# A decoder block on eight cores: another ring slot for one head's key weights, and another engine for its rotary tables

**Trace summary.** How to read it: one execution, slowest core, us unless ns; L and a number is a source line. 1 busy time by engine, 2 the same in 40 slices (tenths; PEclk the granted TensorE clock), 3 DMA queues, 4 the chain that set the end, 5 groups by cost and what they waited for, 6 DMA issues and landing times.

```text
span 1892.9 us, 26670 instructions; the slowest of 8 cores (1884.1 to 1892.9 us)
## 1 busy us (share of the span) xinstructions
PE 1677.1 (89%) x10088; PEld 917.0 (48%) x10088; DVE 669.1 (35%) x1138; ACT 456.7 (24%) x751; POOL 316.4 (17%) x402
## 2 busy tenths in 40 slices
PE   0227789988769999999999999999999999999997
PEld 0006675444337767754444444444444444444476
DVE  1384465799862143153541111111111101111254
ACT  1223355466512212241430000000000000001232
POOL 1455111333342232220000000000000000001010
PEclk9758899999889999999999999999999999999998
DMA  9999563577769788599955343424454344435622
GB/s 206 233 173 191 120 137 56 100 130 131 142 116 167 144 144 145 90 224 194 172 88 100 67 89 67 75 47 76 77 105 88 68 79 77 73 63 92 107 89 91
DMA packets 50972, 219.50 MB, mean 116 GB/s; under 512 B 6560, under 2 KB 20896, under 8 KB 31264
## 3 DMA queue, kind: packets, MB, share of 16 engines
q0 software_dynamic: 25344, 167.78, 52.8%
q1 hardware_dynamic: 25504, 50.02, 8.5%
HBM read 370.87 MB, written 10.49 MB: 201 GB/s over the span
## 4 chain that ended last, share of the span: by engine, by line
PE 77%; DMA 11%; DVE 8%; issue 2%; POOL 1%; ACT 1%; SPq 0%; DVEq 0%; ACTq 0%; POOLq 0%
PE psum L977 32%; PE psum L987 16%; PE psum L888 6%; PE psum L968 5%; PE psum L879 5%; PE psum L804 5%; DMA ring<-w_ada 2%; DMA xb<-xT 2%; PE psum L822 2%; DMA ring<-w_out 2%; DMA ring<-w_in 2%; DMA sinq_sb<-sinq 1%; DVE acc L1315 1%; DMA xp<-po 1%; DVE w L1479 1%
## 5 line engine op out<-in xcount | busy, mean ns | idle before, releaser
L977 PE MATMUL psum<-h,ring 128*128 128x512 bf16 x2816 | 608.4, 379 | 0.0
L977 PEld LDWEIGHTS psum<-h,ring 128*128 128x128 bf16 x2816 | 275.6, 98 | 332.3 <-issue 0.6
L1715 DVE TENSOR_TENSOR act<-psum,sgb 128x512 bf16<-128x512 f32 x88 | 60.8, 691 | 530.1 <-PE psum L977 529.2
L1261 ACT ACTIVATE sgb<-psum 128x512 bf16<-128x512 f32 x88 | 52.4, 597 | 688.0 <-PE psum L977 688.0
L987 PE MATMUL psum<-act,ring 128*128 128x512 bf16 x836 | 180.8, 379 | 2.1 <-DVE act L1715 2.1
L1646 DVE SCALAR_TENSOR_TENSOR x<-psum,g,x 128x512 f32<-128x512 f32 (+1 forms) x109 | 74.8, 686 | 287.6 <-PE psum L987 220.1
L879 PE MATMUL psum<-h,ring 128*128 128x512 bf16 x512 | 115.5, 388 | 21.6 <-DMA ring<-w_in 12.5
L987 PEld LDWEIGHTS psum<-act,ring 128*128 128x128 bf16 x836 | 81.6, 98 | 101.2 <-issue 3.0
L987 PE MATMUL psum<-act,kept 128*128 128x256 bf16 (+1 forms) x858 | 125.0, 308 | 0.0
L804 PE MATMUL psum<-ring,h 128*128 128x256 bf16 x1024 | 118.8, 280 | 6.2 <-DMA ring<-w_in 6.2
L822 PE MATMUL psum<-h,ring 128*128 128x512 bf16 x512 | 114.5, 383 | 0.0
(11 more groups left out here) (226 smaller groups left out, 1654.3 us busy)
## 6 DMA issues: line engine op xcount, KB each, us to landing
ring<-w_ada POOLq DMA_DIRECT2D x48, 1024.0 KB, 17.0
ring<-w_gu POOLq DMA_DIRECT2D x44, 1024.0 KB, 9.5
ring<-w_in POOLq DMA_DIRECT2D x24, 1024.0 KB, 16.5
xb<-xT SPq DMA_DIRECT2D x16, 1024.0 KB, 29.1
ring<-w_out POOLq DMA_DIRECT2D x16, 1024.0 KB, 21.4
ring<-w_dn POOLq DMA_DIRECT2D x19, 704.0 KB, 7.2
kept<-w_dn POOLq DMA_DIRECT2D x13, 704.0 KB, 23.0
x<-xmT SPq DMA_DIRECT2D x4, 2048.0 KB, 28.9
```

Of the source, the lines that this page charges most:

```text
L977: ins = e.matmul(p, w[:, int(kind == "up"), kc, :], t.h2[:, kc, tok(g)], start=(kc == 0), stop=(kc == 15))
L1261: e.activation(t.sgb[k % 2][:], p, AF.Silu).then_inc(free_of(s, gates[k]), 1)
L1715: e.tensor_tensor(t.act[:, f % 22, tok(g)], p, t.sgb[k % 2][:], op=ALU.mult).then_inc(free_of(s, ("up", f, g)), 1)
```

**Starting point.**

- median of the timed runs: 1900.15 us
- profiled execution, its own time: 1893.94 us
- its span (slowest core, core 5): 1892.9 us
- TensorE busy, matmuls: 1677.1 us (89%)
- VectorE / ScalarE / GpSimd busy: 669.1 / 456.7 / 316.4 us
- span by chain: TensorE / DMA / VectorE: 77% / 11% / 8%
- sine table of the queries: issue, landing: 487.67 us, 27.27 us later
- last matmuls before the values of head 0 end: about 563 us

**Reference program.**

```python
h = rms_norm(x, norm1_w) * (1.0 + sc1) + sh1          # sh1, sc1, g1, sh2, sc2, g2 = silu(c) @ w_ada + b_ada
q, k, v, g, u = split(h @ w_in)
q = rotary(q.reshape(bsz, seq, 4, 256), pos)           # 4 heads
k = rotary(k.reshape(bsz, seq, 4, 256), pos)
ret_out = silu(g) * head_group_norm(retention(q, k, v))
ssm_g = gelu(s5_scan(u, ...))                          # 64 groups of 16 channels, complex diagonal state
ssm_out = ssm_g * sigmoid(ssm_g @ w_glu + b_glu)
x = x + g1 * (concat([ret_out, ssm_out]) @ w_out)
h = rms_norm(x, norm2_w) * (1.0 + sc2) + sh2
gate, up = split(h @ w_gate_up)
x = x + g2 * ((silu(gate) * up) @ w_down)
return rms_norm(x, final_norm_w)
```

**Change tried.** The key weights of head 0 (`wk`) trade ring places with its value weights (`wv`): `wk` goes to slot 4, where the u weights were, and GpSimd issues it in S5 block 6 behind the sums of that block; `wv` goes to slot 0 behind the query weights. The slots of the later blocks are dealt out in another order, and from the seventh late block on each still replaces the block five places before it. The four tables are issued by ScalarE in its block 5, behind the copies of the first two units of u of block 7, cosine and sine of the queries first, and no longer by SyncE.

```diff
--- before.py
+++ after.py
@@ -134,7 +134,7 @@
 def middle_blocks():
     b = []
     for cc in range(8):
-        b += [(("wq", "wk")[cc - 6], 0)] if cc >= 6 else []
+        b += [(("wq", "wv")[cc - 6], 0)] if cc >= 6 else []
         b += aps(cc)
     return b
 
@@ -143,7 +143,7 @@
     b = []
     for h in range(4):
         b += [("wq", h), ("wk", h)] if h else []
-        b += [("wv", h)] + aps(8 + 2 * h) + [("wg", h)] + aps(9 + 2 * h)
+        b += [("wv" if h else "wk", h)] + aps(8 + 2 * h) + [("wg", h)] + aps(9 + 2 * h)
     return b + back_blocks()
 
 
@@ -199,9 +199,8 @@
         put(b, (0, 1, 3)[i % 3], [last[(0, 1, 3)[i % 3]]])
     for cc in range(8):
         put(("wu", cc), 5 + cc % 2, [last[5 + cc % 2]] if cc >= 2 else [last[4]])
-    order = [4, 2] + [(0, 1, 3)[(len(middle) + k) % 3] for k in range(3)]
     for i, b in enumerate(late_blocks()):
-        n = order[i % 5]
+        n = (2, 1, 3, 4, 0)[(i - 1) % 5] if i else 4
         put(b, n, [("wu", 6), ("wu", 7)] if i == 0 else [last[n]])
     kept = []
     for j in range(16 - NBOTH):
@@ -543,13 +542,6 @@
         u_across(cc)
         if cc < 7:
             xp_from(cc + 1)
-        if cc == 6:
-            for g in range(4):
-                full_wait(e, t, s, ("u", 7, g))
-            for x, y in ((t.cosk, d.cosk), (t.sink, d.sink)):
-                e.dma_start(out=x[:], in_=y[:]).then_inc(s.d_kt, 16)
-            e.dma_start(out=t.cosq[:], in_=d.cosq[0]).then_inc(s.d_q, 16)
-            e.dma_start(out=t.sinq[:], in_=d.sinq[0]).then_inc(s.d_q, 16)
     for h in range(1, 4):
         freed_wait(e, s, ("q", h - 1, 0, 1))
         freed_wait(e, s, ("q", h - 1, 1, 1))
@@ -673,13 +665,13 @@
     for block in pending + [("wu", 2)]:
         pool_load(e, d, t, s, block)
     pending = middle_blocks()[3:] + late_blocks() + [("dn", 1, ft) for ft in range(NBOTH, 16)]
-    pending.remove(("wv", 0))
+    pending.remove(("wk", 0))
     for cc in range(8):
         wsum(cc, 0); wsum(cc, 1)
         if cc < 5:
             pool_load(e, d, t, s, ("wu", cc + 3))
         if cc == 6:
-            pool_load(e, d, t, s, ("wv", 0))
+            pool_load(e, d, t, s, ("wk", 0))
         fin(cc, 0); fin(cc, 1)
         while released(pending[0]) <= PLACE[("ap", cc)]:
             pool_load(e, d, t, s, pending.pop(0))
@@ -1164,6 +1156,11 @@
             gelu(cc - 1, 0); gelu(cc - 1, 1)
         if cc < 6:
             u_out(cc + 2, 0); u_out(cc + 2, 1)
+        if cc == 5:
+            e.dma_start(out=t.cosq[:], in_=d.cosq[0]).then_inc(s.d_q, 16)
+            e.dma_start(out=t.sinq[:], in_=d.sinq[0]).then_inc(s.d_q, 16)
+            e.dma_start(out=t.cosk[:], in_=d.cosk[:]).then_inc(s.d_kt, 16)
+            e.dma_start(out=t.sink[:], in_=d.sink[:]).then_inc(s.d_kt, 16)
         if cc < 7:
             lbt(cc + 1)
             tables(cc + 1)
```

**Estimate beforehand.** The prediction took TensorE to bound the kernel, with time to gain only around S5 blocks 6 and 7: 5.1 us gained less up to 2.2 given back, so 3 to 5 us faster, 1896.0 us, between 1888 and 1899.5.

**Effect.** About level: a run takes 0.23% less time than it did.

The kernel after takes 1895.54 us, the kernel before in the same comparison 1900.4 us: ratio 0.9977, 95% interval 0.9969 to 0.9985. The gain is small, and the first comparison shows more of it than the second. Medians here are over all timed executions; the ratios and the mean spans leave out those in which the cores of one die ran longer at a lower granted clock, and without them the kernel before has a median of 1898.7 us in the first four experiments and not 1900.5.

What follows compares the result with a forecast made beforehand.

Steps and rivals of the forecast that it cites:

- faster by 3 to 5 us: Stretch around S5 blocks 6 and 7: 5.1 us gained, up to 2.2 given back; more if modulation blocks land soon.
- a gain of 5.1 us: First query rotary: VectorE's 5.14 us idle for the tables goes, and everything behind moves up by 5.1 us.
- the 9.19 us: TensorE's wait for the bank the first query rotary frees; shrinks but stays, the other 4 us being VectorE's own work.
- the earlier issue and the order: ScalarE issues the query tables some 10 us sooner than SyncE did, and the key tables no longer stand ahead.
- the 12.46 us: TensorE's wait for the key weights; it goes, since they come into a slot that is free early.
- a wait of about the same length: At block 7's modulation product: the 12.46 us come back as a wait for the last of GpSimd's three loads.
- taken it as unchanged: GpSimd's three loads behind the query rotary: the last lands 24.7 us behind the first issue, as before, at about 547.3.
- up to 2.2 us: Second key pair, behind the new wait: low clock, 32 matmuls taking 9.27 us against 7.08, gives back up to 2.2 us.
- The way to the slower side: Earlier tables share DMA engines with block 6's rearranged u and delay its products: about 1903 us; chance of slower 0.06.

Runs made afterwards that it cites:

- the first comparison: The whole change timed against the kernel before: 1895.54 us against 1900.4, ratio 0.9977.
- the first four experiments: Against 1900.5 us before: tables alone 1897.02, ring places alone 1902.33, whole change with modulation blocks ahead of value weights 1882.89, query tables first on SyncE 1899.41.
- second comparison: The unaltered whole change and the kernel before timed once more, on another chip: 1895.39 us against 1897.06, ratio 0.9994.

**Why the prediction was right, and what in it was too large.**

The forecast was 1896.0 us, faster by 3 to 5 us; measured were 1895.54 us, 4.9 us below before, and in a second comparison 1895.39 us, 1.7 us below (ratios 0.9977 and 0.9994). All of the gain is the tables'; the key weights' new ring place made the touched stretch longer and not shorter. In the main the mechanism held as forecast; that the number was met to 0.5 us is in part luck, as the sum below shows.

**The main cause: the query tables come before VectorE asks for them.** The forecast took a gain of 5.1 us from that, VectorE's idle time on the slowest core, and not the 9.19 us for which TensorE had stood still. That held: TensorE's wait fell to 3.9 us (core 4) and did not vanish. The size was that of one core. As a mean of all eight, VectorE's first rotary moved up by 3.3 to 4.0 us (from 12.6 to 13.3 us behind block 6's first block-diagonal matmul to 9.3). With the tables' part alone the kernel took 1897.02 us against 1900.5, ratio 0.9986, and the stretch from that block-diagonal matmul to the first matmul of the values of head 0 took 57.5 us instead of 61.5. The engine that issues them had no part in it: with the queries' tables merely put first on SyncE, the rotary started just as early (9.3 us). The forecast had named the earlier issue and the order. Either may be enough: issued from ScalarE, all four tables had landed by 490.3 us on core 4, 23 us before the rotary. The earlier issue with the key tables still first was not run.

**The key weights' wait turned into another wait.** The forecast said that the 12.46 us would come back as a wait of about the same length, since GpSimd still issues three 1 MB loads behind the query rotary and the last of them is needed in block 7. It did: on one core 10.55 + 5.19 us for the two modulation blocks, where only one wait had been forecast. From the issue to the last of the three it took 24.6 to 25.3 us, as a mean of eight cores, against 23.9 to 24.3 before; the forecast had taken it as unchanged. With the ring places alone the kernel took 1902.33 us, ratio 1.0013, and the stretch 63.8 us. Those loads were held back by their order alone. The modulation blocks replace blocks that on core 4 were used up at 508.4 us, 18 us before the loads were issued. But they stand behind the value weights, which replace the query weights (last matmul until 519.5 us) and which GpSimd issues only behind both halves of the query rotation, at 525.95; the DMA engines are idle meanwhile (busy share 0.01 in the 14 us before). With the kernel after changed only in that they were issued ahead of the value weights, they were no longer waited for: 1882.89 us, ratio to before 0.9908, a stretch of 43.9 us.

**The clock gives back part.** The forecast had up to 2.2 us for matmuls that run slowly behind the new wait. Behind a wait of 10.55 us, between the two halves of the modulation product, the granted clock was 0.50 (1.2 of 2.4 GHz), and it was 0.52 where the second key pair began, against 1.00 before. From the second of these halves to the values of head 0 it took 12.4 us instead of 11.0, which is 1.4 us. The Trainium skill, "TensorE: Matmul & The Clock Gate", Part 1, has the array at one of two rates, half when it has been idle; the 0.50 behind the wait in this trace agrees. Another 0.7 to 1.0 us lies between the issue of the loads and the second half, so some 2 us in all. That the ring places cost this second part is not shown: with the tables' part alone, and so with the old ring places, that step took 24.6 us too.

**The sum.** What the traces bear out is 3.3 to 4.0 less about 2: 1.8 us in the first pair of traces, 1.4 in the second, with up to 1.2 us between two traces of one kernel. The term that was mis-sized is VectorE's idle time, 5.14 us of the slowest core where the mean of eight was 3.9 in that trace and 3.3 in another; the forecast's 3 to 5 us is therefore above what the touched stretch gives, although the first comparison measured 4.9 (interval of the ratio 0.9969 to 0.9985). The other 3 us of it have no place in the traces: what lies ahead of the stretch took 500.2 us before and 502.8 after, what lies behind it 1328.3 and 1328.6 (means of eight cores). The second comparison, ratio 0.9994 (0.9984 to 1.0003), does not show them, and there the mean span of all eight cores fell by 0.6 us only, from 1890.4 to 1889.8 (standard error 0.5). Whether they belong to the change is open; that the first comparison came out high by its spread is likely and not shown.

**The way to the slower side** was that the tables, issued earlier, would hold up the rearranged u of block 6. That did not happen: the cosine and sine tables of the queries landed 6.0 and 7.4 us behind their issue (core 4), and no new wait of TensorE appeared in front of block 6's products. From the last step of block 5 to the first of them it took 12.9 us, as before.

**What to carry to other kernels.**

When a wait for a load is to be removed, look at what is issued beside it: if several loads leave one engine in order, the last one needed in the same stretch is the next wait, and moving only the first gained nothing here (with the ring places alone the stretch grew from 61.5 to 63.8 us). Look for a stretch in which the DMA engines are idle and loads with free destinations stand behind a blocked one in the same engine's program; putting them in the order in which their destinations come free, on top of the change, took another 15 to 16 us off the stretch (from 58.9 to 59.7 us down to 43.9), where the whole change had taken off 1.4 to 1.8. And price a removed wait by the idle time of the engine that needed the data, over all cores, and not by the idle time of the engine behind it on the slowest. Then look at the ends of the cores too: with the tables' part alone the stretch was 4.0 us shorter on average, and four of the cores ended 3.3 us sooner, the other four 0.4 us.

**What the runs showed of the hardware.**

- Three loads of 1 MB (as stored), issued together by GpSimd when the DMA engines were all but idle, beside two 0.5 MB tables from SyncE, took 23 to 26 us to be all in use, in each of the seven traces in which they were issued together, on every core. That held whether the first of them was the key weights or the value weights.
- In the kernel after, the same four 0.5 MB tables landed 6.0 to 10.8 us behind their issue from ScalarE near 478 us, 8 to 9 us ahead of the issue of the two modulation blocks of block 6, and in the kernel before 13.7 to 27.1 us behind their issue from SyncE near 485 us, right behind those blocks (core 4). With the query tables first on SyncE the four took 14.7 to 27.1 us, so the issuing engine did not make them fast. The Trainium skill, "DMA: Bandwidth & Descriptors", Issuing engines are not separate DMA queues, says that DMAs of all issuing engines share the same 16 DMA engines and interleave; the slow landings beside GpSimd's loads agree.
- The kernel before had medians of 1900.4, 1898.7 and 1896.4 us in three comparisons (over the executions that the ratios use), the last two on different chips. Its touched stretch, averaged over eight cores, took 61.5 and 60.3 us in two traces, and the part of it up to the rotary, 13.3 and 12.6 us before, took 9.3 us in every trace with the tables moved or reordered. A difference of 0.1 to 0.2% was told more surely there than by the medians.
